# Pooled rows kept in a buffer per chunk, the halo copied a tile ahead, and filler products on TensorE

**Trace summary.** How to read it: one execution, slowest core, us unless ns; L and a number is a source line. 1 busy time by engine, 2 the same in 40 slices (tenths; PEclk the granted TensorE clock), 3 DMA queues, 4 the chain that set the end, 5 groups by cost and what they waited for, 6 DMA issues and landing times.

```text
span 2853.6 us, 40457 instructions; the slowest of 8 cores (2837.0 to 2853.6 us)
## 1 busy us (share of the span) xinstructions
PE 2762.8 (97%) x16288; PEld 1433.6 (50%) x16288; DVE 1569.9 (55%) x2717; ACT 1038.3 (36%) x1718; POOL 431.6 (15%) x611
## 2 busy tenths in 40 slices
PE   7869999999999999999999999999999999999998
PEld 5445555555545555544444555555544555556445
DVE  4547346566676567476347224656656656752333
ACT  5223234434554444233123213443445444423113
POOL 3122101111111011132121100111111101000110
PEclk8879999999999999999999999999999999999999
DMA  8264645877567447445554554587756644345662
GB/s 183 44 77 64 80 60 61 138 109 115 104 111 95 54 62 104 60 59 74 76 73 60 80 67 59 69 132 107 114 104 111 88 61 62 47 60 113 81 83 79
DMA packets 408599, 241.07 MB, mean 84 GB/s; under 512 B 44958, under 2 KB 398654, under 8 KB 408380
## 3 DMA queue, kind: packets, MB, share of 16 engines
q0 software_dynamic: 365936, 181.70, 51.6%
q1 hardware_dynamic: 42044, 56.50, 6.3%
q10 hardware_dynamic: 432, 0.29, 0.0%
HBM read 392.20 MB, written 28.83 MB: 148 GB/s over the span
## 4 chain that ended last, share of the span: by engine, by line
PE 86%; DVE 7%; issue 3%; ACT 2%; DMA 2%; POOL 1%; SPq 0%; DVEq 0%; POOLq 0%; ACTq 0%
PE ps L570 86%; DVE arena L607 2%; DVE arena L602 1%; DVE hT L602 1%; DMA ngs<-arena 1%; DVE xT L592 1%; ACT arena L585 1%; DVE gb L592 1%; ACT L585 1%; DVE arena L592 0%; DVE fth L602 0%; DMA arena<-xin 0%; POOL arena L613 0%; POOL fslot L622 0%; DVE xT L602 0%
## 5 line engine op out<-in xcount | busy, mean ns | idle before, releaser
L570 PE MATMUL ps<-hT,fslot 128*128 128x512 bf16 (+1 forms) x7040 | 1354.4, 350 | 41.8 <-DVE xT L592 19.1
L570 PEld LDWEIGHTS ps<-hT,fslot 128*128 128x128 bf16 x7040 | 631.4, 98 | 706.0 <-DVE hT L602 20.6
L570 PE MATMUL ps<-gb,fslot 128*128 128x512 bf16 (+1 forms) x3376 | 645.3, 349 | 8.2 <-DVE gb L592 6.7
L585 ACT ACTIVATE fth<-ps 128x512 f32<-128x512 f32 (+1 forms) x440 | 231.4, 530 | 913.5 <-PE ps L570 807.8
L592 DVE TENSOR_TENSOR gb<-fth,ps 128x512 bf16<-128x512 f32 (+1 forms) x440 | 266.2, 607 | 484.9 <-PE ps L570 453.8
L622 POOL DMA_DIRECT2D fslot<-ffn_w x270 | 234.7, 871 | 1591.8 <-PE ps L570 1554.1
L570 PEld LDWEIGHTS ps<-gb,fslot 128*128 128x128 bf16 x3376 | 301.4, 98 | 326.2 <-DVE gb L592 9.9
L592 DVE TENSOR_TENSOR xT<-ps,xT 128x512 f32<-128x512 f32 (+1 forms) x576 | 325.8, 607 | 128.6 <-PE ps L570 127.7
L585 ACT ACTIVATE arena<-arena 128x512 f32<-128x512 f32 (+4 forms) x429 | 208.9, 520 | 353.3 <-DVE arena L607 131.6
L585 ACT ACTIVATE arena<-ps 128x512 f32<-128x512 f32 (+7 forms) x381 | 191.8, 528 | 292.1 <-PE ps L570 246.6
L570 PE MATMUL ps<-hT,gslot 128*128 128x512 bf16 (+1 forms) x1440 | 287.0, 349 | 4.1 <-DVE gb L592 3.3
(11 more groups left out here) (61 smaller groups left out, 1366.4 us busy)
## 6 DMA issues: line engine op xcount, KB each, us to landing
fslot<-ffn_w POOLq DMA_DIRECT2D x234, 512.0 KB, 7.3
gslot<-gla_w_in POOLq DMA_DIRECT2D x32, 512.0 KB, 8.0
arena<-sg_in SPq DMA_DIRECT2D x64, 256.0 KB
ngs<-arena SPq DMA_DIRECT2D x64, 256.0 KB
fslot<-ffn_w POOLq DMA_DIRECT2D x36, 384.0 KB, 6.6
arena<-xin SPq DMA_DIRECT2D x17, 512.0 KB
y<-arena SPq DMA_DIRECT2D x17, 512.0 KB
gslot<-gla_w_in POOLq DMA_DIRECT2D x32, 256.0 KB, 6.6
```

Source lines behind the costliest of these rows:

```text
L570: return P.add("pe", lambda e: e.matmul(out, lhsT, rhs, start=start, stop=stop), reads=[lhsT, rhs], writes=[out], took=max(k, 128) / 2400. ...
L585: return P.add("act", lambda e: e.activation(out, in_, func, bias=bias, scale=scale), reads=reads, writes=[out], took=took)
```

**Old kernel.**

- Time, median of 3 runs: 2855.11 us
- Profiled execution: its own time, span of its slowest core: 2855.17 us, 2853.6 us
- TensorE busy (matmul): 2762.8 us, 97%
- VectorE, ScalarE, GpSimd busy: 1569.9, 1038.3, 431.6 us
- Mean granted clock of TensorE on the eight cores: 0.985 to 0.989

**Task.**

```python
def pool_mixer(u, ctx, pos, w_pool, scale):
    # u: normed rows; ctx: the 15 normed rows before them
    ext = jnp.concatenate([jnp.zeros((B, 1, D)), ctx, u], axis=1)
    cs = jnp.cumsum(ext, axis=1)
    # windows 2, 4, 8, 16, one for each 256 channels
    sums = cs[:, 16:] - lag          # lag: cs, w rows earlier
    pooled = sums / counts           # counts = min(pos + 1, w)
    diff = pooled - u
    y = einsum('btgc,gcd->btgd', diff, w_pool) * scale
    return y, ext[:, -15:]

def trunk(...):
    for i in range(4):
        h = rmsnorm(x, norm_mix[i])
        x = x + (pool_mixer if i % 2 == 0 else gla_mixer)(h, ...)
        x = x + (silu(hf @ w1) * (hf @ w3)) @ w2    # hf = rmsnorm(x, norm_ffn[i])
    return rmsnorm(x, norm_final), states
```

**Change tried.** Every chunk has its own buffer (`EC`, 32 columns for the halo and 512 for rows), and after a tile's work GpSimd copies its last w - 1 rows to the front, for the tile behind. The scan starts w - 1 columns early from zero, so that no last sum is carried. A sample chunk is written by VectorE straight to its strided place, and ScalarE makes the packed copy. Input rows go through three buffers with two loads ahead, where there were four and three. And `merge` calls `fill` before each step that has products: if by its estimate the step's operands come more than 0.8 us late, products of a tile of ones with itself, into a free PSUM bank, are recorded in front of it; nothing reads them.

```diff
@@ merge
+        P.trial_end = P.trial
...
+        if fill is not None:
+            dry(pick, False)
+            wait = P.trial_end - P.at["pe"] - max(0.0, P.work - 0.3)
+            if P.work > 0.0 and wait > 0.8:
+                fill(int((wait - 0.4) / 0.0563))
         pick.fn()
@@ buffers
-        EB = [PA.f(528) for _ in range(4)]
-        WB = [PA.f(512) for _ in range(2)]
-        HAL = PA.f(128).rearrange("p (c n) -> p c n", c=8)
-        WL = PA.f(8)
+        EC = PA.f(8 * 544).rearrange("p (c n) -> p c n", c=8)
+        WB = [PA.f(528) for _ in range(2)]
@@ input_steps
-                    io = iobuf4[t % 4]
+                io = iobuf[t % 3]
...
-            ahead = 3 if plain else 2
+            steps += [p[0] for p in pairs[:2]]
@@ pool_prompt_steps
-                    if si == 0:
-                        memset("pool", Eb[:, 0:16], 0.0)
-                    else:
-                        cp("pool", Eb[:, 0:16], HAL[:, c, :])
-                    stt(Eb[:, 16:16 + n], xT[:, c, t0:t0 + n], vcol(V_MIX + l * 8, c), rs[:, 0:n],
+                    lo = 33 - w
+                    stt(Eb[:, 32:32 + n], xT[:, c, t0:t0 + n], vcol(V_MIX + l * 8, c), rs[:, 0:n],
                         ALU.mult, ALU.mult)
-                    cp("pool", HAL[:, c, :], Eb[:, n:n + 16])
...
-                    scan(Wb[:, 0:n], Eb[:, 16:16 + n], Eb[:, 16 - w:16 - w + n],
-                         0.0 if si == 0 else WL[:, c:c + 1], ALU.add, ALU.subtract)
+                        scan(Wb[:, 0:n + w - 1], Eb[:, lo:32 + n], Eb[:, lo - w:32 + n - w], 0.0, ALU.add, ALU.subtract)
+                        stt(hT[:, c, t0:t0 + n], Wb[:, w - 1:w - 1 + n], 1.0 / w, Eb[:, 32:32 + n], ALU.mult, ALU.subtract)
...
                     if si < 3:
-                        cp("pool", WL[:, c:c + 1], Wb[:, n - 1:n])
+                        cp("pool", Eb[:, 33 - w:32], Eb[:, n + 33 - w:n + 32])
+            def clean():
+                memset("dve", EC[:, :, 0:32], 0.0)
@@ pool_sample_steps
-                    stt(USc[:, :], xT[:, c, t0:t0 + n], vcol(V_MIX + l * 8, c), rs[:, 0:n], ALU.mult, ALU.mult)
-                    cp("pool", ES[:, :, 15:23], USc[:, :].rearrange("p (b t) -> p b t", b=16))
+                    stt(ES[:, :, 15:23], xT[:, c, t0:t0 + n].rearrange("p (b t) -> p b t", b=16), vcol(V_MIX + l * 8, c),
+                        rs[:, 0:n].rearrange("p (b t) -> p b t", b=16), ALU.mult, ALU.mult)
+                    cp("act", USc[:, :].rearrange("p (b t) -> p b t", b=16), ES[:, :, 15:23])
@@ build_program
+        def keep(k):
+            b = banks.free[0]
+            cell = P.cells.get((b.name, 0))
+            if k < 1 or (cell is not None and cell[0] is not None and cell[0].end > P.at["pe"] + 0.1):
+                return
+            for _ in range(min(k, 200)):
+                mm(b[:, 0:128], onesb[:, :], onesb[:, :])
+
+        merge(P, banks, [fring, gring], counts, flat, groups, 0.15, BEHIND, keep)
```

More of the change, by code:

```diff
@@ L400, with merge @@
 HOLD = 0.3
-def merge(P, banks, rings, counts, main, groups, slack, behind):
+def merge(P, banks, rings, counts, main, groups, slack, behind, fill):
     qm = collections.deque(main)
@@ L876, in build_program @@
         USc = PA.f(128)
[L877 to L880, removed]
         IF = Area(PA.at)
-        iobuf4 = STG + [IF.f(1024) for _ in range(2)]
+        iobuf = STG + [IF.f(1024)]
         def input_steps(si):
@@ L887, in input_steps, with load, turn @@
             steps = []
-            plain = True
             def one(t):
-                io, hi, lo = iobuf[t % 2], ihi[t % 2], ilo[t % 2]
-                if plain:
-                    io = iobuf4[t % 4]
-                def s1():
+                io = iobuf[t % 3]
+                def load():
                     dma("sp", io, xin[t * 128:(t + 1) * 128, :])
[L898 to L902, removed]
+                def turn():
                     for half in range(2):
@@ L906, in s2 @@
                             c = half * 4 + cc
[L907 to L914, removed]
+                            mm(pb[:, cc * 128:(cc + 1) * 128], io[:, c * 128:(c + 1) * 128], ident)
+                        cp("act", xT[:, half * 4:half * 4 + 4, t * 128:(t + 1) * 128],
                            pb[:, :].rearrange("p (c n) -> p c n", c=4))
                         banks.put(pb)
-                return s1, s2, conv
+                return Step(load, urgent=True), Step(turn)
             pairs = [one(t) for t in range(t0 // 128, (t0 + n) // 128)]
-            ahead = 3 if plain else 2
[L920 to L927, removed]
+            steps += [p[0] for p in pairs[:2]]
+            for i, (_, turn) in enumerate(pairs):
+                if i + 2 < len(pairs):
+                    steps.append(pairs[i + 2][0])
+                steps.append(turn)
             return steps
@@ L960, in s @@
                     en = ebn.next()
-                    Eb = EB[en % 4]
+                    Eb = EC[:, c, :]
                     Wb = WB[en % 2]
-                    if si == 0:
-                        memset("pool", Eb[:, 0:16], 0.0)
-                    else:
-                        cp("pool", Eb[:, 0:16], HAL[:, c, :])
-                    stt(Eb[:, 16:16 + n], xT[:, c, t0:t0 + n], vcol(V_MIX + l * 8, c), rs[:, 0:n],
+                    lo = 33 - w
+                    stt(Eb[:, 32:32 + n], xT[:, c, t0:t0 + n], vcol(V_MIX + l * 8, c), rs[:, 0:n],
@@ L968, in s @@
                         ALU.mult, ALU.mult)
-                    cp("pool", HAL[:, c, :], Eb[:, n:n + 16])
                     if w == 2:
                         if si == 0:
-                            cp("dve", Eb[:, 15:16], Eb[:, 16:17])
-                        tt("dve", hT[:, c, t0:t0 + n], Eb[:, 15:15 + n], Eb[:, 16:16 + n], ALU.subtract)
-                        return
-                    scan(Wb[:, 0:n], Eb[:, 16:16 + n], Eb[:, 16 - w:16 - w + n],
-                         0.0 if si == 0 else WL[:, c:c + 1], ALU.add, ALU.subtract)
@@ L977, in s @@
-                    if si < 3:
-                        cp("pool", WL[:, c:c + 1], Wb[:, n - 1:n])
[L979 to L983, removed]
-                return s
@@ L985, in pool_prompt_steps @@
-            return (norm_stat_steps(si, got, need) + [Step(chunk(c), urgent=True) for c in range(NCH)]
+                            cp("dve", Eb[:, 31:32], Eb[:, 32:33])
+                        tt("dve", hT[:, c, t0:t0 + n], Eb[:, 31:31 + n], Eb[:, 32:32 + n], ALU.subtract)
+                    else:
+                        scan(Wb[:, 0:n + w - 1], Eb[:, lo:32 + n], Eb[:, lo - w:32 + n - w], 0.0, ALU.add, ALU.subtract)
+                        stt(hT[:, c, t0:t0 + n], Wb[:, w - 1:w - 1 + n], 1.0 / w, Eb[:, 32:32 + n], ALU.mult, ALU.subtract)
@@ new lines, in s @@
+                    if si == 0 and w > 2:
+                        g = c // 2
+                        tt("dve", T15[:, :], Wb[:, w - 1:w + 14], cst[:, C_IC + g * 15:C_IC + (g + 1) * 15], ALU.mult)
+                        tt("dve", hT[:, c, 0:15], T15[:, :], Eb[:, 32:47], ALU.subtract)
+                    if si < 3:
+                        cp("pool", Eb[:, 33 - w:32], Eb[:, n + 33 - w:n + 32])
+                return s
+            def clean():
+                memset("dve", EC[:, :, 0:32], 0.0)
@@ L986, in pool_prompt_steps @@
+            return ([Step(clean)] * (si == 0) + norm_stat_steps(si, got, need) + [Step(chunk(c), urgent=True) for c in range(NCH)]
                     + pool_mm_steps(j, si))
@@ L1051, in outp @@
                     for cc in range(4):
-                        mm(pb[0:15, cc * 128:(cc + 1) * 128], HAL[:, half * 4 + cc, 1:16], ident)
+                        mm(pb[0:15, cc * 128:(cc + 1) * 128], EC[:, half * 4 + cc, 529:544], ident)
                     cp("act", STG[1][0:15, half * 512:(half + 1) * 512], pb[0:15, :])
@@ L1509, in build_program @@
                 each = 6 + NCH + 4 + 8
-                p0, p1, p2 = ps[:each], ps[each:2 * each], ps[2 * each:]
+                p0, p1, p2 = ps[1:each + 1], ps[each + 1:2 * each + 1], ps[2 * each + 1:]
+                side[p].append(ps[0])
                 side[p] += input_steps(0) + p0[:6] + input_steps(1) + p1[:6]
@@ L1523, in build_program @@
         groups = [side[0] + side[1], side[2] + side[3], side[4] + side[5], side[6] + side[7], side[8] + side[9]]
-        merge(P, banks, [fring, gring], counts, flat, groups, 0.15, BEHIND)
+        def keep(k):
[6 more added lines that the diff above has]
+        merge(P, banks, [fring, gring], counts, flat, groups, 0.15, BEHIND, keep)
         P.finalize(nc, stack)
```

**After the run.** The edit saved 0.86% of the run time.

The changed kernel took 2831.77 us (2831.39 to 2832.80), 0.9914 of the time before, 95% interval 0.9895 to 0.9934: about 24.5 us less.

A forecast was written before the change was run, and what follows sets the result against it. TensorE is 97% busy, so time can come only from its idle microseconds and lower clock. Gains of 10, 9, 4 and 5 us (fillers) less about 3 us give about 25 us net: 2830 us, range 2806 to 2854.

The forecast's parts named there:

- The halo: Pooled chunks beside the first FFN: halo copied a whole tile ahead, so VectorE no longer waits for GpSimd; 10, 9 and 4 us.
- the stall near 200 us: TensorE's idle time near 200 us, behind VectorE and GpSimd's queue: 10 of 13.1 us to be won.
- the stretches from 60 to 105 us: Windows 60 to 75 and 90 to 105 us: 9.6 us idle, about 8 us lost at low clock; 9 us won.
- the sample tile and the second pooling layer: Sample tile and second pooling layer: together 4 us to be won.
- about 19 us lost to the clock in four stretches: TensorE's low granted clock in four stretches: about 19 us lost, partly recovered by shorter waits, 5 us more by fillers.
- Loads must still land: Near 200 us: the loads GpSimd was issuing must still land, so 10 of 13.1 us idle is taken.
- The fillers only use time that is already idle: Filler products on TensorE: use only idle time but hold the clock; 5 us gained beyond the shorter waits.
- the 5 us forecast for the clock: Fillers holding TensorE's clock: 5 us gained beyond what the shorter waits recover.
- Against it stand about 3 us: Losses of about 3 us: one input buffer fewer at the start, longer scans, and fillers that overrun.
- Longer scans: Pooling scans lengthened by up to 15 columns of 512: part of the about 3 us of losses.
- The way in which the time was to end slower: Lateness misjudged: up to 200 products, 11 us, before ready operands; a few such steps give near 2870 us; slower 0.09.

**Why the prediction was right, and where its sum was not.**

**Main cause.** The gain of about 24.5 us (2855 to 2832 us) comes from VectorE no longer waiting for small copies that stand in GpSimd's queue behind weight loads. In the kernel before, VectorE stood still for 18.97 us near 200 us until a copy of 0.21 us had its turn, and TensorE behind it for 14.9 us. With those copies put on VectorE, and buffers, scans and input as before, the stall was gone and the old kernel took 0.9918 of its time (0.9889 to 0.9947). That this equals the whole change (0.9914) is chance: in the change a larger gain stands against a loss at the input. From TensorE's first product with FFN weights to the end, the old kernel with its copies on VectorE is 31.2 us faster than without, and the change without fillers 38.7 us. What gives the other 7.5 us was not told apart: a buffer for every chunk, the sample chunks, the order of the steps, or the copies that VectorE is spared. The Trainium skill, "TensorE: Matmul & The Clock Gate", section "Architectural detail: the array is 16× 32×32, not 1× 128×128", says that ACT and DVE are strict FIFOs, and GpSimd one for each of its own cores; the trace agrees, as the copy ran at 201.22 us, straight after the load issued at 200.35 us.

**The total was right, partly by luck: two of its terms were too small, one had the wrong sign, and these errors cancelled.** The forecast was 25 us net. In pieces, the change without fillers and with the old input buffers took 0.9868, about 38 us less (29 to 46 by the interval); the lost input buffer with its load ahead gave back 14.6 us (2816.1 to 2830.7), and the fillers came to nothing that shows (0.9927 without them, 0.9914 with them).

- **The halo: right in mechanism, too small.** The prediction took 10 us for the stall near 200 us, 9 us for the stretches from 60 to 105 us, 4 us for the sample tile and the second pooling layer, 23 in all. With fillers and input cost taken away, 33 us (304.5 to 271.9) had been won by the first store of the pooled state, and 37 by the second. The term that fell short most is the stall: the products with FFN weights that ran from 188 to 220 us in the kernel before took 16.1 us less, not 10. Those between 85 and 117 us took 10.7 us less, where 9 were forecast, and those between 117 and 170 us, which had no term, 4.2. When the waits went, TensorE's idle in the first 300 us fell from 50.0 to 26.9 us, and its clock rose without fillers from 0.89 to 0.95. The second pooling layer, forecast with the sample tile at 4 us, gave 4.2 to 6.4 us between the two stores in the kernels that had the new halo; the sample tile was not measured apart.
- **The clock was counted over idle time too.** The forecast spoke of about 19 us lost to the clock in four stretches, and of about 8 in two of them beside their idle time. Whole stretches times the missing clock give 20.9 and 8.6 us, but idle time loses nothing by a low clock: over the busy time of the same rows it is about 11 and 6 us (an estimate, with the mean clock of each stretch).
- **"Loads must still land": right.** TensorE's waits for FFN weights in the first 300 us went from 2.6 to 4.5 us, which is far less than the wait that was removed.
- **"The fillers only use time that is already idle": wrong at the start.** By the program's estimate the first input was late, and it put 175 products, 11.36 us, in front of the first transposes. On the chip these could start at 7.4 us, as they did in the kernel without those 175, which took 2826.56 us, 5.2 less. The other 706 gained 4.1 us (2830.67 without any, 2826.56 with these), so the 5 us forecast for the clock was about what they give, and the start took it back. Both are differences of the slowest core; the median core of the three kernels differs by 1.1 us at most. The old kernel with all fillers took 1.0024 of its time: its clock rose to 1.00 in the first 75 us, but TensorE was waiting for others there, with a wait of 13.6 us for VectorE still in place, so that a faster clock bought nothing.
- **"Against it stand about 3 us": the term most out of size.** The lost input buffer with its load ahead cost 14.6 us alone. With three buffers and two loads ahead, TensorE waited 13.9 us for input rows instead of 3.1, and the first product with the pooling weights started at 67.6 us instead of 50.6. From 15 to 30 us the transfers moved 213 GB/s with four buffers and 137 with three, both without fillers; the prediction did not ask what kept them so busy.
- **Longer scans cost nothing.** Those of 515 to 527 columns from zero took 1230 to 1255 ns in the mean; those of 512 columns took 1300 ns with a carried sum and 1224 ns from zero.

The way in which the time was to end slower, fillers in front of ready operands, did happen, but the time did not end slower. At the start 175 of them, 11.36 us, cost 5.2 us, as some of the delay is lost to later waits for input. In front of the first FFN products 97 of them, 5.58 us, stood in a wait of 2.14 us, and paid all the same: the 96 products behind them took 20.91 us instead of 26.02, at a granted clock of 1.00 instead of 0.83.

**What to carry to other kernels.**

A small operation that a critical chain needs should not stand in the queue of an engine that also issues blocked loads: look for a wait on such an engine whose releaser took 0.2 us, and move the operation elsewhere or issue it early. Price a buffer given up by the loads that it kept in flight where they set the pace, not by its size. Put filler products only where a trace shows TensorE idle, and expect time from a higher clock only where TensorE itself is what the others wait for.

**What was not expected of the hardware.**

The length of GpSimd's small copies went by what VectorE did beside them, not by their size. GpSimd, kernel before (start, duration, what):

```profile
30.22 1.18 POOL L613 COPY arena<-arena 128x16 f32<-128x16 f32 x1 [0.93 <-DVE arena L602]
...
205.87 0.20 POOL L613 COPY arena<-arena 128x16 f32<-128x16 f32 x1 [0.85 <-DVE arena L602]
207.21 0.71 POOL L613 COPY arena<-arena 128x1 f32<-128x1 f32 x1 [1.14 <-DVE arena L607]
```

VectorE at the same times:

```profile
30.19 1.23 DVE L607 TENSOR_TENSOR_SCAN arena<-arena 128x512 f32<-128x512 f32 x1
...
205.84 1.30 DVE L607 TENSOR_TENSOR_SCAN arena<-arena 128x512 f32<-128x512 f32 x1
207.18 0.69 DVE L602 SCALAR_TENSOR_TENSOR hT<-arena 128x512 bf16<-128x512 f32 x1
```

One column took 0.71 us beside an operation of 0.69 us with two inputs in SBUF, as if it had waited for its end. Sixteen columns took 1.18 us beside one scan and 0.20 us beside another. Over the whole trace 52 copies of 16 columns started while a scan ran, and they fall into two groups: the 36 that started 26 to 28 ns after the scan took 0.20 us, and the 16 that started 30 to 285 ns after it took 1.01 to 1.19 us and ended 8 to 11 ns after the scan. The Trainium skill, "SBUF — State Buffer", section "Who interferes with whom", says that a VectorE instruction with two SBUF inputs contends with a GpSimd instruction that reads SBUF; the one-column copy and the 16 late copies agree with it, while the 36 early ones were not held up. What parts the two groups is not shown: no run was made for this.
